# Modulation products of a two-layer diffusion block: two vectors by 512 columns, dealt over the four 32-column groups of TensorE

### What is the reference?

```python
silu_c, silu_cc = silu(c), silu(c_ctx)               # (1, 1024), (1024,)
for l in range(2):
    mod   = silu_c  @ w_mod[l] + b_mod[l]            # w_mod[l] is 1024 x 6144
    mod_c = silu_cc @ w_mod[l] + b_mod[l]
    sh_a, sc_a, g_a, sh_f, sc_f, g_f = split(mod, 6) # and the same of mod_c
    h = rmsnorm(x, norm_mix[l]) * (1 + sc_a) + sh_a
    x = x + g_a * mixer(h)                           # attention, two kinds a layer
    h = rmsnorm(x, norm_ffn[l]) * (1 + sc_f) + sh_f
    x = x + g_f * moe_ffn(h)                         # 16 experts, two chosen per token
return rmsnorm(x, norm_final)
```

### Which lines change?

The 8 blocks of a chunk are dealt over the four groups of 32 columns of the PE array: block k goes to group k % 4, and its result to the 32 PSUM partitions from 32 * (k % 4) on. Each group adds up two blocks. The stationary piece is 32 columns wide: `silu` is spread to 8 x 32 columns, of which the first two of each block hold the vectors and the rest zeros (a memset on DVE, and a strided output of ACT). The copies out of PSUM now take 128 partitions. The turn into columns has a 128 x 128 stationary operand and the 128 x 2 matrix `quads` as the moving one, which has a one in rows 32c and 32c + 1 for each group c, so that it adds the four partial sums as well. Room is made by keeping `ones` as one column, by `lam_b` sharing columns with `rsum` and `rinv`, and so on.

```diff
-CONSTS = [("ident", P), ("ones", P), ("tri", P), ...
+CONSTS = [("ident", P), ("ones", 1), ("tri", P), ...
...
-        ident, ones, tri = const("ident"), const("ones"), const("tri")
+        ident, ones, tri = const("ident"), const("ones").to_broadcast([P, P]), const("tri")
...
-        silu = sm(16)
+        silu = sm(KD * 32)
...
+        quads = sm(2)
...
-        modrow = [rk[0:2, i * CH:(i + 1) * CH] for i in range(2)]
+        modrow = [rk[:, i * CH:(i + 1) * CH] for i in range(2)]
...
-        modrow1 = [rz[0:2, 8832 - (2 - i) * CH:8832 - (1 - i) * CH] for i in range(2)]
+        modrow1 = [rz[:, 8832 - (2 - i) * CH:8832 - (1 - i) * CH] for i in range(2)]
...
+            def mod_products(out, w, blocks):
+                for k in blocks:
+                    c = 32 * (k % 4)
+                    last = mm(out[c:c + 32, :], silu[:, 32 * k:32 * k + 32], w[:, k, :], start=k < 4, stop=k >= 4)
+                return last
...
                     for i in range(4):
                         last = mm(bank[2 + j % 2][:, 2 * i:2 * i + 2], modrow[j % 2][:, i * P:(i + 1) * P],
-                                  ident[0:2, 0:2], start=True, stop=True)
+                                  quads, start=True, stop=True)
...
-                        for k in range(KD):
-                            last = mm(bank[j % 2][0:2, :], silu.rearrange("p (r k) -> p k r", r=2)[:, k, :],
-                                      slotk[(M0 + j) % SLOTS][:, k, :], start=k == 0, stop=k == KD - 1)
+                        last = mod_products(bank[j % 2], slotk[(M0 + j) % SLOTS], range(KD))
...
-                    last = mm(bank[2 + j % 2][0:2, :], silu.rearrange("p (r k) -> p k r", r=2)[:, k, :],
-                              slotk[(base + j) % SLOTS][:, k, :], start=k == 0, stop=k == KD - 1)
+                    last = mod_products(bank[2 + j % 2], slotk[(base + j) % SLOTS], [k])
...
-            ve.wait_ge(sem("vec_sb"), at("vec_sb", 2))
+            V.memset(silu, 0.0).then_inc(sem("vec_sb"), 1)
+            ve.wait_ge(sem("vec_sb"), at("vec_sb", 3))
             link(V.tensor_copy(tokid_i, const("tokid")))
+            link(V.tensor_reduce(quads, ident.rearrange("p (c m) -> p m c", c=4)[:, 0:2, :], AX, ALU.add))
...
-                        V.tensor_copy(modrow[j % 2], bank[j % 2][0:2, :]).then_inc(sem("mod_row"), 1)
+                        V.tensor_copy(modrow[j % 2], bank[j % 2][:, :]).then_inc(sem("mod_row"), 1)
...
-            A(silu, colv[:, 0:16], ACT.Silu).then_inc(sem("silu_c"), 1)
+            A(silu.rearrange("p (k m) -> p m k", m=32)[:, 0:2, :], colv[:, 0:16].rearrange("p (r k) -> p r k", r=2), ACT.Silu).then_inc(sem("silu_c"), 1)
...
-                    A(modrow1[(c0 + j) % 2], bank[2 + j % 2][0:2, :], ACT.Copy).then_inc(sem("mod1_row"), 1)
+                    A(modrow1[(c0 + j) % 2], bank[2 + j % 2][:, :], ACT.Copy).then_inc(sem("mod1_row"), 1)
```

More of the change, by code:

```diff
@@ L55 @@
 ROWS = NTOK * NE
-CONSTS = [("ident", P), ("ones", P), ("tri", P), ("cos32", LT * 32), ("sin32", LT * 32),
+CONSTS = [("ident", P), ("ones", 1), ("tri", P), ("cos32", LT * 32), ("sin32", LT * 32),
           ("cosT", SEQ), ("sinT", SEQ), ("rot", 32),
@@ L67, in shape_constants @@
     c["ident"] = np.eye(P)
-    c["ones"] = np.ones((P, P))
+    c["ones"] = np.ones((P, 1))
     c["tri"] = (p[:, None] < p[None, :])
@@ L193, in build @@
         con = sb("con", [P, NCON])
-        small = sb("small", [P, 1307])
+        small = sb("small", [P, 1306])
         small_i = sb("small_i", [P, 96], i32)
@@ L209, in sm @@
             so[0] += w
-            assert so[0] <= 1307, so[0]
+            assert so[0] <= 1306, so[0]
             return small[:, so[0] - w:so[0]]
-        ident, ones, tri = const("ident"), const("ones"), const("tri")
+        ident, ones, tri = const("ident"), const("ones").to_broadcast([P, P]), const("tri")
         colv = sm(56)
@@ L224, in build @@
         roots = sm(18)
-        rsum = sm(64)
-        rinv = sm(64)
+        sums = sm(128)
+        rsum, rinv = sums[:, 0:64], sums[:, 64:128]
         tokid_i = small_i[:, 0:4]
@@ L302, in build @@
         wr_sb, br_sb = sm(KD * NE), sm(NE)
-        subln_b, lam_b = sm(64), sm(128)
+        subln_b, lam_b = sm(64), sums
         sink_b, qk_b = sm(8), sm(128)
@@ L1518, in _ @@
                 ac.dma_start(list_dram[l].rearrange("(p n) o -> p (n o)", p=P), zeros_i).then_inc(sem("list_zeroed"), 16)
-            ac.wait_ge(sem("vec_sb"), at("vec_sb", 2))
-            A(silu, colv[:, 0:16], ACT.Silu).then_inc(sem("silu_c"), 1)
+            ac.wait_ge(sem("vec_sb"), at("vec_sb", 3))
+            A(silu.rearrange("p (k m) -> p m k", m=32)[:, 0:2, :], colv[:, 0:16].rearrange("p (r k) -> p r k", r=2), ACT.Silu).then_inc(sem("silu_c"), 1)
             ac.wait_ge(sem("lam_sums"), at("lam_sums", 1))
```

### What did one profiled run look like?

One profiled execution on the slowest core, in us unless ns is written; L12 is line 12 of the kernel. 1 busy time (PEld: TensorE's weight loads), 2 busy tenths in 40 slices (PEclk: granted clock), 3 DMA queues, 4 the chain that ended last, 5 costly groups with the idle time before them and its releaser, 6 DMA issues.

```text
span 1598.7 us, 16348 instructions
## 1 busy us (share of the span) xinstructions
PE 1408.6 (88%) x6170; PEld 939.9 (59%) x6170; DVE 803.2 (50%) x1040; ACT 572.6 (36%) x830; POOL 115.7 (7%) x106
## 2 busy tenths in 40 slices
PE   6999959898977997999999999887994999999991
PEld 1229844477865544666666652756953666666660
DVE  0115231567865343555555536565835455555553
ACT  2004121235452113555555521513412444444451
POOL 0000032000000003000000004020002000000002
PEclk9999988898978998999999999897996999999996
DMA  9970000100007155999999999360012799999942
GB/s 328 385 249 35 0 0 27 53 1 1 1 1 263 66 190 177 349 363 363 362 361 363 350 335 347 115 237 18 1 53 98 259 364 362 363 363 362 362 172 92
DMA packets 138594, 327.33 MB, mean 205 GB/s; under 512 B 6133, under 2 KB 10538, under 8 KB 138410
## 3 DMA queue, kind: packets, MB, share of 16 engines
q1 hardware_dynamic: 125706, 282.43, 49.5%
q0 software_dynamic: 6784, 23.09, 3.9%
q10 hardware_dynamic: 6048, 21.04, 3.3%
HBM read 305.51 MB, written 21.04 MB: 204 GB/s over the span
## 4 chain that ended last, share of the span: by engine, by line
PE 78%; DVE 8%; ACT 6%; issue 3%; DMA 2%; POOL 1%; SPq 1%; POOLq 0%; DVEq 0%; ACTq 0%
PE bank L788 14%; PE bank L767 7%; PE bank L769 7%; PE bank L768 7%; PE bank L638 5%; PE bank L700 5%; PE bank L529 5%; PE bank L546 3%; PE bank L630 3%; PE bank L620 3%; PE bank L601 3%; PE bank L602 3%; PE bank L603 3%; ACT region_q_r L1646 2%; PE bank L861 1%
## 5 line engine op out<-in xcount | busy, mean ns | idle before, releaser
L1277 DVE TENSOR_TENSOR ring_r<-ring,region_z_r 128x2048 fp32r<-128x2048 f32 (+1 forms) x128 | 253.5, 2022 | 144.8 <-ACT region_z_r L1662 144.8
L788 PE MATMUL bank<-ring,region_h 128*128 128x512 f32 x512 | 228.2, 598 | 23.8 <-ACT region_h L1676 23.8
L1662 ACT ACTIVATE region_z_r<-ring 128x2048 fp32r<-128x2048 f32 (+1 forms) x128 | 210.0, 1691 | 75.7 <-PE bank L769 75.7
L768 PE MATMUL bank<-ring_r,region_q_r 128*128 128x512 f32 x512 | 200.6, 392 | 0.0
L767 PE MATMUL bank<-region_z_r,region_q_r 128*128 128x512 f32 x448 | 188.8, 421 | 2.8 <-DVE region_q_r L1268 2.8
L769 PE MATMUL bank<-region_z_r,region_q_r 128*128 128x512 f32 x448 | 176.0, 393 | 0.0
L788 PEld LDWEIGHTS bank<-ring,region_h 128*128 128x128 f32 x512 | 94.6, 190 | 138.4 <-issue 131.0
L638 PEld LDWEIGHTS bank<-region_z,region_h 128*128 128x128 f32 x832 | 113.9, 198 | 14.9 <-issue 7.1
L1601 ACT ACTIVATE region_h<-bank,small 128x512 f32<-128x512 f32 (+1 forms) x128 | 77.7, 607 | 123.6 <-DVE small L1125 103.6
L638 PE MATMUL bank<-region_z,region_h 128*128 128x64 f32 x832 | 111.0, 273 | 2.5 <-DVE region_h L1133 2.4
L768 PEld LDWEIGHTS bank<-ring_r,region_q_r 128*128 128x128 f32 x512 | 97.2, 190 | 26.6 <-issue 7.2
(11 more groups left out here) (257 smaller groups left out, 1847.2 us busy)
## 6 DMA issues: line engine op xcount, KB each, us to landing
ring<-in_w_gate SPq DMA_DIRECT2D x32, 2048.0 KB, 9.5
ring<-in_w_up SPq DMA_DIRECT2D x32, 2048.0 KB, 11.0
ring<-in_w_down SPq DMA_DIRECT2D x32, 2048.0 KB, 9.7
ring<-in_w_mod SPq DMA_DIRECT2D x24, 2048.0 KB, 17.2
y_rows<-region_k ACTq DMA_DIRECT2D x32, 512.0 KB, 7.7
ring<-in_even_w_in SPq DMA_DIRECT2D x3, 2048.0 KB, 7.8
ring<-in_even_w_out SPq DMA_DIRECT2D x2, 2048.0 KB, 8.0
ring<-in_odd_w_in SPq DMA_DIRECT2D x2, 2048.0 KB, 13.2
```

What stands on the lines that cost most here:

```text
L768: mm(bank[2 + j][:, :], xg_hi[u][:, k, :], wl, start=False, stop=False)
L788: last = mm(bank[5 + h][:, :], actT[u][:, j, :], w[:, j, h * 512:(h + 1) * 512], start=j == 0, stop=j == 3)
L1277: ins = V.tensor_tensor(slotk_r[s_][:, k:k + n, :], slotk[s_][:, k:k + n, :], part.bitcast(f32), ALU.subtract)
L1662: ins = A(part, slotk[n % SLOTS][:, k:k + m, :], ACT.Copy)
```

### How fast was the old version?

| | |
|---|---|
| device time, three runs | 1595.23, 1598.3, 1603.82 us (median 1598.3) |
| the profiled execution | span 1598.7 us; no other time of it is given |
| PE, DVE, ACT, POOL busy | 88%, 50%, 36%, 7% of the span |
| DMA | 327 MB, 205 GB/s on the mean |
| layer 0's modulation | about 12 to 118 us |
| part 0, part 1, part 2 | about 573 to 616, 953 to 1002, 1059 to 1083 us |

### Faster or slower?

New time over old: 0.9741, so faster.

The changed kernel takes 1558.99 us (median of 4 runs, 1556.03 to 1561.20) against 1598.1 us (1595.23 to 1603.82) for the kernel before: ratio 0.9741, 95% interval 0.9714 to 0.9767, so 39 us or 2.6% faster. The forecast was 1558 us. The profiled execution took 1559.49 us with a span of 1557.7 us; before, the span was 1598.7 us. One execution of the kernel before took 1744.91 us at a clock of 0.81, where the others have 0.93 and more, and is left out of the ratios.

The account below looks back on a forecast made before the run. PE, busy 88% of the span, was taken as the bound through narrow modulation products, with transfers next in layer 0. Gains of 30.4 + 5.2 + 5.2 = 40.8 us gave 1558 us as a median, range 1547 to 1573.

Parts of the forecast that it names:

- Pace: Modulation products: records started in queue order, a block costs one record's pace of 0.435 us, 3.48 us a chunk, from 6.96.
- the case of four groups at once: Rival for the products: all groups overlap, 1.74 us a chunk, part 0 gains 7.9 us, total 1553 us; chance 0.20.
- Layer 0: Layer 0's modulation: transfers become the bound, 12th chunk lands at 82 us, products end at 85.5 us; 30.4 us gained.
- a last chunk at half clock: Risk in layer 0: a chunk at half clock costs 3.5 us more, if the last one meets it.
- Part 0: Products of one and a half chunks ahead of the router logits: sigmoid and routing come earlier, 5.2 us gained.
- the half chunk: Part 0: its 1.74 us of products cover ACT's copy, needed by the last logits 1.1 us behind the transposes.
- Part 1: Products beside the sum of the experts' results, which is late next: 5.2 us gained of the 20 PE saves.
- The fear for the gathers: Part 1's lower bound of nothing: some 5 MB of weight loads move into the experts' result gathers, DMA at 0.90 already.
- Part 2: Where PE ends and waits for POOL's copies: nothing gained, POOL covers it with 4.69 us of waiting left.
- The turn, the copies, the drain: Turn unchanged near 0.95 us, PSUM copies nothing; drains at mode changes 0.3 us a chunk, about 1 us in all, no term changed.

Follow-up runs that it names:

- the half load: Changed kernel, but layer 0 loads only the first four of each w_mod chunk's eight blocks and uses them twice: 1522.69 us, a single execution.
- the filling: Changed kernel plus matmuls nothing reads in PE's waits: two ahead of each layer 0 chunk, three ahead of the counts, eight behind part 1: 1555.25 us, ratio 0.9719.
- the experiment on one layer: Blocks dealt over four groups in one layer only, the other as before the change: layer 0 alone 1572.48 us (0.9823), layer 1 alone 1584.13 us (0.9899).
- two groups: Changed kernel with blocks dealt over two column groups (k % 2) in place of four, copies and turn on 64 partitions: 1563.59 us, ratio 0.9769.
- layer 1 alone: Blocks dealt over four groups only in layer 1, layer 0 on one group as before the change: 1584.13 us, ratio 0.9899.
- the two cuts: Layer 0's second expert weighting and addition on DVE left out, in the changed kernel (1552.31 us) and the one before (1598.11 us), one execution each.
- Pairs in a row: Changed kernel with block k on group k // 2, so four records in a row go to one group: 1560.26 us, ratio 0.9744.

### Why was the prediction right, and where not?

**Pace: wrong step.** "If PE starts its records in order, the second record of a block can overlap only the first one of the next block" failed. It gave 3.48 us a chunk; measured were 1.86 us at full clock, the case of four groups at once, which had a chance of 0.20 and the time 1553 us. (The rule itself was also counted short: a chunk that stands alone would take nine paces, 3.9 us, since the first record overlaps with none.) That the time came out nearer to the forecast than to the rival is luck. Three things took back what the right pace gives. The last chunk ran mostly at half clock, 3.43 us in place of the rival's 1.7, which by coincidence is what the forecast had for one record's pace a block. The counts lost 1.2 us to the clock. And the end of the profiled execution lost 1.8 us by chance.

**Layer 0: 30.4 forecast, 29.6 measured.** The bound by transfers is as foreseen and shown by the half load together with the filling. Over several executions the gain is nearer to 26.5 us (see the experiment on one layer), so the agreement to 0.8 us is partly chance. The 12th chunk landed at 82.87 instead of 82 us, and took 3.43 us. The forecast had named a last chunk at half clock as a risk; it took it as an exception. It has become common: 9 of the 12 chunks run wholly or mostly at half clock. From 30 us on PE waits for seven of them, 2.5 us at the longest.

**Part 0: 5.2 forecast, 7.6 measured up to the sigmoid.** This is the term mis-sized by the pace; the rival's 7.9 us was near. With two groups, output product to sigmoid takes 78.5 us, with four 75.9 us and before 83.6 us: 5.1 and 7.6 us. Of this 1.2 us went again by the write of the lists: the counts run at half clock. Their four steps take 2.73 us in place of 1.50 us, the last of them, L739, 1.24 us where L733 took 0.66 us. Before, PE had products ahead of the counts and was busy 4.58 of the 5 us behind the sigmoid, at full clock; now it is busy 2.14 of 5 us at a clock of 0.76. (ACT's copy, which the forecast put 1.1 us behind the transposes, is there 0.6 us behind them; the half chunk covers either.) The windows, before and after, and the counts:

```profile
589.00:594.00 5.00, 4.58 (x17) 1.60 (x17) 4.45 (x17) 1.10 (x3) 0.00 (x0) 1.00 0.05 2
```

```profile
551.00:556.00 5.00, 2.14 (x17) 1.13 (x16) 4.17 (x16) 1.31 (x3) 0.00 (x0) 0.76 1.02 418
556.00:559.20 3.20, 2.90 (x16) 2.84 (x20) 1.07 (x6) 0.00 (x0) 0.00 (x0) 0.50 1.04 399
```

From sigmoid to list write it is 10.9 to 11.0 us in every kernel that has four groups there, layer 1 alone among them, and 9.7 us in those with one group or two. With two groups the clock was low for part of the wait as well (0.66 from 552 to 557 us, PE busy 4.59 of 5 us), but the counts found it full again.

**Part 1: 5.2 forecast, 5.6 measured** (375.1 - 369.4, from the first expert product to the weights' copy). That the sum of the experts' results is late next was right, and shown by the two cuts. From the start of the last square to the weights' copy it is 1.39 us, against 1.37. The fear for the gathers had nothing to it: they had DMA at 1.00 in place of 0.90 and the first sum came 37.4 us earlier, the first expert product before it 36.7 us.

**Part 2: 0 forecast, 0.5 measured.** POOL's copies start 42.9 us earlier, the weights' copy ahead of them 42.4 us.

**The turn, the copies, the drain: nothing, right.** The turn takes 0.98 us for 8 records from its start to the next product, as before. A drain at each change of mode, which the forecast put at 0.3 us a chunk, does not show: with half the bytes a chunk takes 1.86 + 0.98 us with nothing between. The 0.16 us that it rested on are the difference between the length of a record and the pace; no row ties them to a drain.

**The end.** From the attention of layer 1 to its output product the changed kernel takes 70.0 us, the one before 68.2 us. This lost 1.8 us. It is scatter that goes with the clock: the other kernels show 67.5 to 69.8 us over the same code. Pairs in a row, which does not differ from the changed kernel there, takes 67.5 us at a mean clock of 0.95; the changed kernel had 0.90, the one before 0.91. The sum was 40.8 us by the forecast and is 41.0 us in the span; against it the trace has -0.8 us in layer 0, +2.4 in part 0, -1.2 at the counts, +0.4 in part 1, +0.5 in part 2, +0.8 in two stretches that were not priced (up to chunk 0, and from the lists to the first expert product), and -1.8 at the end (rounded).

### What carries over to other kernels?

A narrow float32 product gained here by the number of column groups used, in both orders that were tried; but work out first what is late next at each place, since 97 us of PE's time were worth 39 us here. An engine that gets faster than its loads begins to wait, and here PE's waits cost it clock: the 3.7 times faster chunk ran at half speed where it counted, and in layer 0 two groups did as well as four. A stretch that agrees with the forecast in one pair of profiles can still be off: ask what other executions of the same code show before a difference of 1 or 2 us is explained. Where a step's price rests on a mechanism that no row shows, ask how much of the price the next bound would let through; here it was about 3 us of 41, so the forecast could be wrong on the mechanism and right on the time.

### What the hardware did that was not expected

- Four column groups overlap in full for 128 x 512 in float32, 1.86 us for 16 records against 6.96 us, with consecutive records on one group too (1.95 us).
- PE's clock fell to its half level, 1.2 GHz, again and again where products that take 1.9 us were followed by waits of 0.8 to 2.5 us for the next chunk: 0.66 granted on the mean from 35 to 80 us, against 0.94 with two groups, 0.99 with filling, and 1.00 from 30 to 58 us with half the bytes.
- Filling helped only where it was over before the work that it served: in layer 0 it gave 2.1 us; ahead of the counts it brought the clock back (0.50 from 552 to 555 us, then 1.00) but held them up for 1.5 us.
- DVE's weighting and POOL's addition, 1.28 and 2.34 us alone, took 3.36 and 3.30 us when they met.
